# Seventeen of twenty-five narrow projection blocks move from the retention stage into the foreign operands' stage of a hybrid diffusion step

## The diff under test

- Retention keeps 8 narrow blocks (`EARLY` = 8: `WR` and `RG`): 4 before `turn 0`, 1 before each other turn, 1 after. Then come both `foreign` steps and the heads' rounds, with the own keys' matmuls (`last`) after head 4's sum.
- Foreign keys are formed by pair of heads, 8 instructions in place of 2, and each pair's matmuls wait for and release their own piece.
- Masks get four buffers (two in `np_sig`'s space); masks 0 and 1 are made between the second direction's keys, 2 and 3 before the scores, and 4 to 7 in the rounds. The edge states' sums come later, the final states' first product in round 1. The tables of the own rotation are waited for apart from the foreign ones.
- `foreign_operands` gets the other 17 blocks, in an `order` shared by SP, ScalarE and TensorE. ScalarE copies them without Sigmoid, which one instruction in `own_operands` applies to all 17 afterwards.
- GpSimd has no work in `foreign_operands`: the convolutions' middle products go to ScalarE (`centre`), all else of it to VectorE. `sq` takes `sw`'s space, so `square` waits for the decays; `kc` gets two buffers; `fo_wa` has one instead of two.

The core of the diff (the old `foreign_operands` is removed whole and not repeated):

```diff
+EARLY = RG + PAIRS
@@ retention
-    for job, before in ([(("turn", 0), 6)] + [(("turn", n), 1) for n in range(1, 4)] +
-                       [(("foreign", r), 2) for r in range(2)] + [(("score", 0), 1)]):
-        order += [next(blocks) for _ in range(before)] + [job]
+    for n, before in enumerate((4, 1, 1, 1)):
+        order += [next(blocks) for _ in range(before)] + [("turn", n)]
+    order += list(blocks) + [("foreign", 0), ("foreign", 1), ("score", 0)]
     for h in range(H):
-        order += [next(blocks)] + [("score", h + 1)] * (h + 1 < H) + [("sum", h)]
-    order += list(blocks)
+        order += [("score", h + 1)] * (h + 1 < H) + [("sum", h)] + [("last", 0)] * (h == LAST_AT)
...
-        early = ((cos, "c_cos"), (sin, "c_sin"), (fcos, "c_fcos"), (fsin, "c_fsin"))
+        early = ((cos, "c_cos"), (sin, "c_sin"))
+        turns = ((fcos, "c_fcos"), (fsin, "c_fsin"))
...
-        LATE_AT = 6
+        LATE_AT = 4
...
-                        A(narrow[:, n, :], ps[n % 2][:], ACT.Sigmoid if n >= DG else ACT.Copy).then_inc(copied, 1)
+                        A(narrow[:, n, :], ps[n % 2][:], ACT.Copy).then_inc(copied, 1)
...
-                        decays(n)
-                    if step == "score" and n >= 2:
+                        decays(2 * n)
+                        decays(2 * n + 1)
+                    if step == "score" and n >= 4:
                         decays(n)
...
-                        pe.wait_ge(fk_s, n + 1)
                         for j in range(PAIRS):
+                            pe.wait_ge(fk_s, n * PAIRS + j + 1)
...
+                def decayed_keys(r, j):
+                    if r:
+                        dve.wait_ge(kvf_s, j + 1)
+                    ...
+                def mask_of(h):
+                    dve.wait_ge(mask_e, 2 * h + 2)
+                    link(TT(mt[h % 2][:], mt[h % 2][:], diff[:, 2:4], ALU.mult))
+                    TT(mask[h % 4], mt[h % 2][:, 0], mt[h % 2][:, 1], ALU.add).then_inc(mask_u, 1)
+                for j in range(PAIRS):
+                    decayed_keys(0, j)
                 dve.wait_ge(in_l, 16 * len(late))
+                for j in range(PAIRS):
+                    decayed_keys(1, j)
+                    if j < 2:
+                        mask_of(j)
+                    if j == 2:
+                        ...                       # silu of RG
+                ...                               # halo mask
+                for h in range(2, 4):
+                    mask_of(h)
+                ...                               # qs, edge, its four sums, ok
                 for h in range(H):
-                    ...                           # mask h made here
+                    ...
+                    TT(pm[u][:], psc[u], mask[h % 4], ALU.mult).then_inc(pm_s, 1)
+                    ...                           # h == 1: fin
+                    if h + 4 < H:
+                        dve.wait_ge(pm_s, h + 1)
+                        mask_of(h + 4)
@@ foreign_operands
+    blocks = iter(range(EARLY, NARROW))
+    more = lambda n: [("narrow", next(blocks)) for _ in range(n)]
+    order = [("gates", 0)] + more(2)
+    for j in range(PAIRS):
+        order += [("centre", j + 1)] * (j + 1 < PAIRS) + [("square", j)] + [("gates", j + 1)] * (j + 1 < PAIRS)
+        order += more(1) + [("norm", j)] + more(3 if j < PAIRS - 1 else 2)
...
+            @block.sync
+                sp.dma_start(wa[:], d["rw_fwa"][0]).then_inc(inw_s, 16)
+                ...                               # reset, real; then in order:
+                    if step == "narrow":
+                        m = n - EARLY
+                        if m >= NW:
+                            sp.wait_ge(mm_done, m - NW + 1)
+                        sp.dma_start(w[m % NW][:], d["w_narrow"][n]).then_inc(in_w[m % NW], 16)
+                    if step == "gates" and n:
+                        sp.wait_ge(za_s, n)
+                        sp.dma_start(wa[:], d["rw_fwa"][n]).then_inc(inw_s, 16)
...
+            @block.scalar
+                def centre(j):
+                    if j >= 2:
+                        act.wait_ge(kept_s, j - 1)
+                    A(kc[j % 2][:], wide[:, WK + j, OWN_W:EDGES], ACT.Copy, scale=cols[:, j, 4:5]).then_inc(kmid_s, 1)
+                    A(fv[:, j, :], wide[:, WV + j, OWN_W:EDGES], ACT.Copy, scale=cols[:, j, 7:8]).then_inc(vmid_s, 1)
+                ...                               # norm(j): Ln, Exp, then the three Exp of the decays, as before
+                    if step == "square":
+                        act.wait_ge(kc_s, n + 1)
+                        act.wait_ge(u_s, n + 1)
+                        A(sq[n % 2][:], kc[n % 2][:], ACT.Square, scale=cols[:, n, 13:14]).then_inc(sqr_s, 1)
+                    if step == "narrow":
+                        m = n - EARLY
+                        act.wait_ge(mm_done, m + 1)
+                        A(narrow[:, n, :], ps[m % 2][:], ACT.Copy).then_inc(copied, 1)
...
+            @block.tensor                         # gates(n), norm(n) as before; narrow:
+                        pe.wait_ge(in_w[m % NW], 16 * (m // NW + 1))
+                        if m >= 2:
+                            pe.wait_ge(copied, m - 1)
+                        for k in range(KD):
+                            mm = MM(ps[m % 2][:], w[m % NW][:, k, :], h_own[:, k, :], start=(k == 0), stop=(k == KD - 1))
...
+            @block.vector
+                def conv(out, n, j, q, mid_s):    # the middle product is already in out
+                    TT(t[:, :, 1:CH], x[:, :, 0:CH - 1], before[:, :, 1:CH], ALU.mult)
+                    link(TT(t[:, :, 0:1], edge(n, 0), before[:, :, 0:1], ALU.mult))
+                    dve.wait_ge(mid_s, j + 1)
+                    link(TT(out, out, side[:], ALU.add))
+                    ...                           # the same for the other side
+                def keys(j):                      # conv of kc
+                def values(j):                    # conv of fv, then times real
+                def decays(j):                    # scan, half of the last, add, subtract; u_s
+                def keep(j):                      # kd, kk, kd * kc; kept_s
+                def finish(j):
+                    dve.wait_ge(norm_s, 2 * j + 2)
+                    link(TT(kk[j], kk[j], sq[u][:], ALU.mult))
+                    link(TT(a[u][:], a[u][:], kk[j], ALU.mult))
+                    dve.wait_ge(e_s, 3 * j + 3)
+                    TT(kk[j], kk[j], u2[u][:], ALU.mult)
+                    TT(kd[j], kd[j], cum[u][:], ALU.mult)
+                    TT(fx[:, j, FB, :], a[u][:], cum[u][:], ALU.mult).then_inc(done_s, 1)
+                keys(0)
+                values(0)
+                for j in range(PAIRS):
+                    decays(j)
+                    keep(j)
+                    if j + 1 < PAIRS:
+                        keys(j + 1)
+                        values(j + 1)
+                    finish(j)
@@ own_operands, ScalarE, after the second direction's gates
+                        A(narrow[:, DG:NARROW, :], narrow[:, DG:NARROW, :], ACT.Sigmoid).then_inc(open_s, 1)
```

More of the change, by code:

```diff
@@ L493, in retention @@
     NW = 3
-    order, blocks = [], iter([("narrow", n) for n in range(NARROW)])
-    for job, before in ([(("turn", 0), 6)] + [(("turn", n), 1) for n in range(1, 4)] +
-                       [(("foreign", r), 2) for r in range(2)] + [(("score", 0), 1)]):
-        order += [next(blocks) for _ in range(before)] + [job]
+    LAST_AT = 4
+    order, blocks = [], iter([("narrow", n) for n in range(EARLY)])
+    for n, before in enumerate((4, 1, 1, 1)):
+        order += [next(blocks) for _ in range(before)] + [("turn", n)]
+    order += list(blocks) + [("foreign", 0), ("foreign", 1), ("score", 0)]
     for h in range(H):
-        order += [next(blocks)] + [("score", h + 1)] * (h + 1 < H) + [("sum", h)]
-    order += list(blocks)
+        order += [("score", h + 1)] * (h + 1 < H) + [("sum", h)] + [("last", 0)] * (h == LAST_AT)
     QS, KS = slice(1024, 1536), slice(0, 512)
@@ L540, in retention @@
         sig = sb("np_sig", [P, PAIRS, OWN_W])
+        spare = sig[0:TM].rearrange("p j t -> p (j t)")
+        both = lambda t: t.rearrange("p (t i) -> p t i", t=2)
+        mask = [sb(f"r_mask{u}", [TM, 2, OWN])[:] for u in range(2)] + [both(spare[:, u * 2 * OWN:(u + 1) * 2 * OWN]) for u in range(2)]
         ps = [pb(f"np_ps{u}", [P, OWN_W]) for u in range(2)]
@@ L677, in _ @@
                         mm.then_inc(po_s, 1)
-                pe.wait_ge(ok_s, 1)
-                for r in range(2):
-                    for j in range(PAIRS):
-                        for t in range(2):
-                            mm = MM(pkv[r][:, j, :], ok[:, r, t, j * P:(j + 1) * P],
-                                    own[:, t, 512 + j * P:512 + (j + 1) * P], start=(t == 0), stop=(t == 1))
-                mm.then_inc(kvo_s, 1)
+                    if step == "last":
+                        pe.wait_ge(ok_s, 1)
```

(12 more changed lines are left out.)

360 lines of the change are left out of this document (162 added, 198 removed).

## The program it belongs to

```python
parts = jnp.split(h @ lp['w_in'], IN_SPLITS, axis=-1)
rq, rk, rv, rg, wr, wk, wv, dw, da, dg, gate_a, gate_b = parts
...                                       # retention: q, k rotated, scan over chunks with decays
o, ret_fin = retention_bidir(q, k * RET_DK ** -0.5, v, log_gamma, s_ret0)
y_a = head_norm(o, ...) * jax.nn.silu(rg)
rkv = centred_dwconv(jnp.concatenate([wr, wk, wv], axis=-1), lp['rwkv_conv'])
...                                       # rwkv7_mixer, for each direction d:
kk = heads(k * rwkv_k_k);  kk = kk * lax.rsqrt(sum(kk * kk) + 1e-12)
w_log = -softplus(-(rwkv_w0[d] + tanh(dw) @ rwkv_w2[d])) - 0.5;  decay = exp(-exp(w_log))
a = sigmoid(rwkv_a0[d] + da @ rwkv_a2[d]);  kd = k * (1.0 + (a - 1.0) * rwkv_k_a)
...
g = sigmoid(dg) @ rwkv_g2
merged = sigmoid(gate_a) * br_a + sigmoid(gate_b) * br_b
```

## Where the time went without the edit

| | |
|---|---|
| median of 3 runs | 1603.11 us (1583.49, 1603.11, 1610.18) |
| profiled execution | 1588.22 us; span of its slowest core, core 6: 1586.5 us |
| spans of the 8 cores | 1551.9 to 1586.5 us |
| PE busy | 1301.1 us, 82% |
| DVE busy | 895.6 us, 56% |
| POOL busy | 599.9 us, 38% |
| ACT busy | 295.1 us, 19% |
| narrow weights `np_w` | 25 transfers of 512 KB, 3.7 us each from issue to landing |

### Its profile

The page is one execution under the profiler, slowest core; times in us unless marked ns, Lnnn a source line. Parts: engine busy times, 40 slices in busy tenths (PEclk is TensorE's granted clock), DMA queues, the critical chain, the costliest instruction groups (busy, mean ns, idle before and its releaser), DMA issues. The chain is left out here.

```text
span 1586.5 us, 25867 instructions; the slowest of 8 cores (1551.9 to 1586.5 us)
## 1 busy us (share of the span) xinstructions
PE 1301.1 (82%) x10616; PEld 904.6 (57%) x10616; DVE 895.6 (56%) x1828; ACT 295.1 (19%) x553; POOL 599.9 (38%) x559
## 2 busy tenths in 40 slices
PE   6689999969962133888885889899999998899996
PEld 4679999969861032778875888534333332333331
DVE  3576511163369998677754326545567474756442
ACT  3300011122654522222212032101000010000000
POOL 1300000000066772277612002555666565566641
PEclk8589999989965555899998887788999999999998
DMA  9535201053340000000002626998999999999993
GB/s 299 190 136 199 117 29 52 27 160 121 101 147 1 0 19 1 3 4 4 4 3 94 193 80 202 301 312 250 320 311 324 337 324 311 306 325 325 327 315 103
DMA packets 74485, 264.82 MB, mean 167 GB/s; under 512 B 12212, under 2 KB 14836, under 8 KB 70400
## 3 DMA queue, kind: packets, MB, share of 16 engines
q0 software_dynamic: 52832, 200.83, 39.3%
q1 hardware_dynamic: 19840, 62.02, 11.7%
q10 hardware_dynamic: 1696, 0.33, 0.1%
HBM read 261.92 MB, written 1.23 MB: 166 GB/s over the span
## 5 line engine op out<-in xcount | busy, mean ns | idle before, releaser
L2048 PE MATMUL pe_acc<-pe_v,pe_ws 128*32 128x512 f32 (+2 forms) x704 | 343.6, 617 | 13.1 <-DMA pe_v<-in_peer_v,pe_idxT 10.5
L2237 DVE SCALAR_TENSOR_TENSOR pe_p<-pe_u,pe_xb 128x1024 f32<-128x1024 f32 (+1 forms) x176 | 214.9, 1221 | 246.2 <-issue 170.4
L1951 POOL DMA_INDIRECT pe_u<-in_peer_u,pe_idxT x176 | 174.1, 989 | 224.4 <-DVE pe_p L2237 149.4
L1951 POOL DMA_INDIRECT pe_v<-in_peer_v,pe_idxT x176 | 164.6, 935 | 78.8 <-issue 46.9
L2048 PEld LDWEIGHTS pe_acc<-pe_v,pe_ws 128*32 128x32 f32 (+2 forms) x704 | 63.1, 108 | 199.7 <-issue 199.7
L2017 PE MATMUL pe_xb<-pe_x_hi,pe_one 86*128 86x512 f32 x352 | 162.2, 461 | 2.1 <-DVE pe_x_lo L2284 2.1
L2017 PEld LDWEIGHTS pe_xb<-pe_x_hi,pe_one 86*128 86x128 f32 x352 | 69.0, 196 | 148.8 <-DVE pe_p L2237 105.7
L2018 PE MATMUL pe_xb<-pe_x_lo,pe_one 86*128 86x512 f32 x352 | 144.4, 410 | 0.0
L787 POOL TENSOR_TENSOR fv<-wide,op_rw_cols 128x896 f32<-128x896 f32 x4 | 9.5, 2383 | 279.9 <-POOLq L95 279.5
L637 PE MATMUL np_ps<-h_own,np_w 128*128 128x194 f32 x400 | 76.2, 350 | 12.6 <-DMA np_w<-in_w_narrow 9.0
L141 PE MATMUL wp_ps<-h_hi,wp_wh 128*128 128x372 f32 (+1 forms) x216 | 75.4, 349 | 11.9 <-DVE wp_wl L356 6.8
(11 more groups left out here) (425 smaller groups left out, 2647.9 us busy)
## 6 DMA issues: line engine op xcount, KB each, us to landing
md_w<-in_ada_w POOLq DMA_DIRECT2D x17, 1024.0 KB, 6.1
np_w<-in_w_narrow SPq DMA_DIRECT2D x25, 512.0 KB, 3.7
ps_w<-in_peer_wq SPq DMA_DIRECT2D x16, 512.0 KB, 3.5
raw<-in_w_qkv SPq DMA_DIRECT2D x6, 1024.0 KB, 4.9
wp_w<-in_w_wide SPq DMA_DIRECT2D x9, 512.0 KB, 8.2
wide<-in_xT SPq DMA_DIRECT2D x8, 559.0 KB, 11.1
md_lent<-in_ada_w SPq DMA_DIRECT2D x4, 1024.0 KB, 28.5
mg_wb<-in_w_br SPq DMA_DIRECT2D x8, 512.0 KB, 3.8
```

The source lines that it names most:

```text
L1951: pool.indirect_dma_start(out=to[0:rows(n)], out_offset=None, in_=table, in_offset=bass.IndirectOffsetOnAxis(ap=idxT[0:rows(n), n:n + 1], ...
L2048: mm = MM(acc[b * BATCH:b * BATCH + size(b), at], wsel[group_of[m] % 2][0:rows(m), i, 0:size(b)], vb[m % NV][0:rows(m), at], start=(k % ST ...
L2237: V.scalar_tensor_tensor(prod[n % 2][0:r], ub[n % NU][0:r], 1.0, xb[n % 2][0:r], ALU.mult, ALU.mult, accum_out=dots[0:r, n:n + 1]).then_in ...
```

## On the chip

Run time went down by 3.3%.

The changed kernel takes 1535.05 us (median of 4 runs, 1522.79 to 1541.17), the kernel before 1598.05 us in 4 runs beside it (1583.49 to 1610.18): ratio 0.967, 95% interval 0.961 to 0.973, 3.3% faster. Forecast were 1544 us and a range of 1524 to 1572. In some executions the cores of one die show a lower granted clock and take some per cent longer: the ratios leave such executions out, the medians of times include them.

What follows compares the result with a forecast made beforehand. TensorE was taken to bound retention and VectorE, partly waiting for GpSimd, the foreign operands. Gains 41 + 11.5 - 1 = 51.5 us took 1588.2 to 1536.7; half the 14.9 us median offset gave 1544 us, range 1524 to 1572.

Steps and rivals of the forecast that it cites:

- Retention, the clock's term: Retention, behind TensorE's new gap: low clock costs +4.3 us, bounds 0 to +21.3, taken from the pause near 393 us.
- Retention, the rest: Retention: VectorE's list 17.4 us plus 0.6 for keys in pieces, TensorE idle some 5 us; stage gains 41 us, bounds 24 and 46.
- Foreign operands, VectorE's list: Foreign operands: VectorE's new list takes 23.2 us a pair, 92.8 us for four, against 115.75 busy before.
- The 49 us: Foreign operands: about 49 of VectorE's 115.75 us were waiting, and they go.
- Foreign operands, the stalls: Foreign operands: VectorE waits 4 us at pair 0, 1.5 each at pairs 1 and 2, 4.8 at pair 3, 2 at the end.
- a tail at 1.2 GHz: End of foreign operands: two blocks behind the last norm at 1.2 GHz outlast VectorE by 2 us.
- The queue of SP: Foreign operands: in-order weight loads cost nothing outside pair 0; one uncovered wait would be about 3.7 us.
- Own operands: Own operands: one Sigmoid of 3,298 columns takes 3.4 us and costs the stage 1 us, at most 2.1.
- Rival 1: Clock stays low in retention and foreign operands: 1586 us median, no measurable change; chance 0.14.
- Rival 2: Foreign operands: VectorE's long instructions are not GpSimd's doing; 1610 us median, slower than before; chance 0.04.
- Rival 3: Neither gap costs clock and the Sigmoid hides: retention gains 46, foreign operands 18.6, median 1531 us; chance 0.07.
- The step to the median: Whole kernel: half the 14.9 us between median and profiled execution is added to 1536.7, giving 1544 us.

Runs made afterwards that it cites:

- the kernel with 14 repetitions: Changed kernel with the second score's two matmuls issued 14 times over, so TensorE does not pause ahead of the first sum: retention 84.9 us, time 1536.70 us.

## Review

### Why the forecast was right, point by point

**Retention, the clock's term: mis-sized.** The step that failed is "The gap costs clock. [...] I take +4.3, as near the first row, whose pause is the same kind." The old pause had a block behind it, the new one scores and sums, and that decides: with the keys' matmuls behind it the new pause, four times as long as the old one, costs 4.2 us, close to what I took. Undisturbed, the stretch behind the pause takes 21.4 us (384.43 to 405.85 in the kernel with 14 repetitions; the forecast had 21.3). In the changed kernel it takes 33.7 us (383.40 to 417.1), 12.4 more than the forecast's 21.3: inside the bounds of 0 to 21.3, but three times what I took. Profiled at 129.3 us before, less 41, the stage should have had 88.3 us and has 96.4, 8.1 more, and 12.4 less 4.3 is 8.1. That the one term makes up the whole miss is luck: by medians of the eight cores the foreign matmuls began 1.2 us later than forecast from the stage's start, the way from there to the first sum took 0.8 more, and behind TensorE's end came 2.3 us instead of about 4.2. The gain misses by only 5.3, since the core I read was short in this stage: 129.3 us against a median of 132.1. The page of the Trainium skill that the prediction named, "TensorE: Matmul & The Clock Gate", section on HAM oscillation, describes bursts that begin again at the low clock after each wait. The traces agree for the pauses of 1.08 us and more ahead of the sums; at 0.66 us three cores of eight kept the clock, and in the foreign stage pauses of 1.6 us between blocks did not cost it (below).

**Retention, the rest: right.** VectorE's list from the first foreign product to the first score's product took 17.9 us on core 3 (364.81 to 382.71); forecast were 17.4 and 0.6. The new pause was forecast at some 5 us and is 6.93: TensorE's foreign matmuls and two scores took 13.5 us (362.98 to 376.48), where I had 14.5, and the first product with the mask, 0.7 us until the sum can begin, was left out. Making masks early and keys in pieces is worth 5.0 us (the run without).

**Foreign operands, VectorE's list: right.** 93.0 us against 92.8, every product at 1.09. That much of its 115.75 us had been waiting for GpSimd was read from two rows and is now shown in both directions, by taking GpSimd out (99.3) and by putting it back (121.1). The 49 us put on it stay a difference of two sums, which no run measures.

**Foreign operands, the stalls: too large.** Forecast 4 + 3 + 4.8 + 2 = 13.8 us. Measured on core 3: 1.18 us at the end of pair 0 (4 forecast), 0.22 each for pairs 1 and 2 (3 together), 3.67 for pair 3 (4.8), and no tail (2): ScalarE's last copies began at 516.25 and took 0.53, VectorE's last product ended at 520. The forecast had no term for the largest but one, 3.07 us ahead of the first scan, which waits for the first gates. So 8.4 us stand against 13.8, with one stall missing and four too large. I had taken a third of the low clock's delay in pairs 1 and 2 and a tail at 1.2 GHz; TensorE, with blocks to do between waits, stood at 0.86 over the stage instead of 0.53. The queue of SP cost nothing outside the stage's start: there TensorE stood idle for 8.41 us until the first gates' weights had landed, most of it under VectorE's first two convolutions.

**Own operands.** The Sigmoid over 3,298 columns took 3.00 us (3.4 forecast) and delayed VectorE by 0.23 us (1 forecast).

**Rivals.** Rival 1 (the clock stays low in both stages) was half true, in retention, where it cost 12.4 of its 21.3 us; in the foreign stage it didn't come. Rival 2 is refuted by the run with GpSimd back. Rival 3's 46 us in retention is what filling the pause gives (132.1 less 85.8); its foreign stage of 99.5 us was not reached there (102.9).

**The step to the median: luck.** The stages' sum gave 1536.7 us; to it I added half the distance between the kernel before's median and its profiled execution, for no reason in the kernel. The median came at 1535.05, closer to the bare sum than to 1544.

**What stays open.** Why at a pause of 0.66 us one core keeps the clock and another loses it; no run here varies that alone. Nor does the length of a pause decide by itself. The 1.63 us ahead of a sum in the kernel before cost the clock on all eight cores, while pauses of as much ahead of a block in the changed kernel's foreign stage did not on any of the six cores that had them; core 3:

```profile
466.08 2.80 PE L971 MATMUL nf_ps<-h_own,nf_w 128*128 128x194 f32 x16
470.51 2.87 PE L971 MATMUL nf_ps<-h_own,nf_w 128*128 128x194 f32 x16 [1.64 <-ACT narrow L936]
```

Both blocks ran at the full clock. Blocks stood on both sides here, and small matmuls there; no run tries other lengths with blocks around them. That the last two stages gained 5 us together is no more than their spread.

### What to carry to other kernels

When work is taken out of a TensorE stage, price what the new pause does to the matmuls behind it, and look at which matmuls those are: a row of an old pause gives its cost only if the same kind of work follows. Keep some of the movable work to plug the pause, or put the matmuls that bring the clock back (here those of 128x128x194 and 96x128x128) right behind it. And two-input products of VectorE beside GpSimd's are no parallel work: count GpSimd's time as VectorE's before calling a stage balanced.

### What the runs showed of the hardware that I had not expected

- Ahead of a sum, a pause of TensorE of 1.08 us was enough to bring the clock from 2.4 to 1.2 GHz on all eight cores, one of 0.66 us on five of eight; one of 0.41 us (the kernel with three blocks in the pause) on none. Between two blocks of 128x128x194, 1.6 us did not.
- At 1.2 GHz, 20.8 us of unbroken 64- and 96-row matmuls (scores and sums) didn't bring the clock back; the own keys' 32 matmuls (96x128x128) did so while they ran, on every core of every kernel in which it had fallen (they took 5.6 to 7.2 us instead of 3.84), and blocks of 128x128x194 did too. The same scores and sums hold the clock at 1.00 if it is up when they begin.
- VectorE's products and GpSimd's exclude each other whole: 14 columns took 2.07 us instead of 0.18, ending with GpSimd's instruction.
